# GpSimd computes the low parts of the first two weight pieces in each stage that begins with a norm

**Trace summary.** One profiled execution on the slowest core, in us unless ns is written; L12 is line 12 of the kernel. 1 busy time (PEld: TensorE's weight loads), 2 busy tenths in 40 slices (PEclk: granted clock), 3 DMA queues, 4 the chain that ended last, 5 costly groups with the idle time before them and its releaser, 6 DMA issues. The chain is left out here.

```text
span 1562.2 us, 23401 instructions
## 1 busy us (share of the span) xinstructions
PE 1443.9 (92%) x8807; PEld 1243.0 (80%) x8807; DVE 1157.0 (74%) x2067; ACT 847.6 (54%) x1612; POOL 0.2 (0%) x4
## 2 busy tenths in 40 slices
PE   3999998997989999989999898899997999999888
PEld 3888888996868888878887885788886988788766
DVE  6888788877679987798888666886668557636564
ACT  2545445553456454475444566655455666746663
POOL 0000000000000000000000000000000000000000
PEclk9999999998999999999999999999998999999999
DMA  9999876640046898559887151495555264445200
GB/s 370 352 314 343 302 232 219 213 136 1 1 148 239 290 341 293 198 198 327 295 294 247 57 196 41 151 314 196 196 181 170 87 218 160 111 139 160 80 1 28
DMA packets 197382, 306.16 MB, mean 196 GB/s; under 512 B 10551, under 2 KB 158998, under 8 KB 197270
## 3 DMA queue, kind: packets, MB, share of 16 engines
q1 hardware_dynamic: 196464, 304.40, 57.1%
q10 hardware_dynamic: 806, 0.26, 0.1%
HBM read 303.59 MB, written 1.05 MB: 195 GB/s over the span
## 5 line engine op out<-in xcount | busy, mean ns | idle before, releaser
L915 PE MATMUL bank<-u_hi_lo,w_hi 128*128 128x512 f32 x1344 | 472.7, 396 | 10.2 <-DVE arena L981 10.2
L914 PE MATMUL bank<-u_hi_lo,w_lo 128*128 128x256 f32 x1176 | 327.9, 279 | 0.0
L970 DVE TENSOR_TENSOR w_lo<-weight_ring,w_hi 128x1024 fp32r<-128x1024 f32 x264 | 308.0, 1219 | 17.8 <-ACT w_hi L940 17.1
L915 PEld LDWEIGHTS bank<-u_hi_lo,w_hi 128*128 128x128 f32 x1344 | 246.1, 188 | 62.7 <-DVE arena L981 14.5
L940 ACT CAST w_hi<-weight_ring 128x1024 fp32r<-128x1024 f32 x264 | 260.5, 1047 | 39.9 <-DMA weight_ring<-in_ffn_w_gate_dram 26.9
L914 PEld LDWEIGHTS bank<-u_hi_lo,w_lo 128*128 128x128 f32 x1176 | 221.7, 189 | 7.3
L837 PE MATMUL bank<-src_hi,wp_hi 128*128 128x256 f32 (+2 forms) x672 | 192.7, 301 | 2.2 <-ACT src_hi L434 1.7
L837 PE MATMUL bank<-src_hi,wp_lo 128*128 128x256 f32 (+2 forms) x672 | 181.8, 285 | 0.0
L837 PE MATMUL bank<-src_lo,wp_hi 128*128 128x256 f32 (+2 forms) x672 | 181.5, 285 | 0.0
L353 DVE SCALAR_TENSOR_TENSOR zT<-weight_ring,silu_c,zT 128x1024 f32<-128x1024 f32 x126 | 161.6, 1282 | 4.6 <-DMA weight_ring<-in_mod_w_dram 1.8
L2964 DVE TENSOR_TENSOR wp_lo<-weight_ring,wp_hi 128x1024 fp32r<-128x1024 f32 (+1 forms) x79 | 94.6, 1213 | 74.1 <-ACT wp_hi L2933 73.9
(11 more groups left out here) (382 smaller groups left out, 2308.7 us busy)
## 6 DMA issues: line engine op xcount, KB each, us to landing
weight_ring<-in_mod_w_dram SPq DMA_DIRECT2D x72, 1024.0 KB, 7.0
weight_ring<-in_ffn_w_gate_dram SPq DMA_DIRECT2D x44, 1024.0 KB, 5.9
weight_ring<-in_ffn_w_up_dram SPq DMA_DIRECT2D x44, 1024.0 KB, 5.5
weight_ring<-in_ffn_w_down_dram SPq DMA_DIRECT2D x44, 1024.0 KB, 8.4
weight_ring<-in_hyb_w_in_dram SPq DMA_DIRECT2D x16, 1024.0 KB, 8.2
weight_ring<-in_w_in_e_dram SPq DMA_DIRECT2D x16, 1024.0 KB, 8.0
weight_ring<-in_w_in_o_dram SPq DMA_DIRECT2D x13, 1024.0 KB, 5.2
weight_ring<-in_hyb_w_out_dram SPq DMA_DIRECT2D x4, 1024.0 KB, 5.0
```

What stands on the lines that cost most here:

```text
L914: nc.tensor.matmul(bank[:, 0:SEQ], w[1], u[:, 0:SEQ], start=False, stop=False, skip_group_check=True)
L915: last = nc.tensor.matmul(bank[:, :], w[0], u, start=kt == 0, stop=kt == KT - 1, skip_group_check=True)
L970: nc.vector.tensor_tensor(part_view(wl, n, part), raw, part_view(wh, n, part).bitcast(F32), ALU.subtract).then_inc(w_lo.sem, w_lo.up())
```

**Timings so far.**

- median of 3 runs: 1565.59 us
- the profiled execution: 1564.0 us, span 1562.2 us
- PE busy: 1443.9 us (92%)
- DVE busy: 1157.0 us (74%)
- ACT busy: 847.6 us (54%)
- POOL busy: 0.2 us (0%), 4 instructions
- TensorE clock granted, mean: 0.976 of full speed

**Reference program.**

```python
def swiglu(u, w_gate, w_up, w_down):
    return (jax.nn.silu(u @ w_gate) * (u @ w_up)) @ w_down

def adaln_sublayer(x, m, f, ln_g, ln_b):
    shift, scale, gate = m[:, None, 0], m[:, None, 1], m[:, None, 2]
    y = f(x * (1 + scale) + shift)
    return layer_norm(DEEPNORM_ALPHA * x + (1 + gate) * y, ln_g, ln_b)
```

**Patch.** In the seven stages with a norm head, GpSimd computes `raw - high` for the two weight pieces of the stage's first step. VectorE's call inside the head does nothing now, and behind the head VectorE waits until both are there (the count of the semaphore then goes on in order). In the stages with projections the ring's slot is freed by GpSimd's count. The feed-forward stage that opens the kernel is unchanged.

```diff
--- before.py
+++ after.py
@@ -959,12 +959,23 @@
                     nc.scalar.copy(hh[:, j % HELD, :], hf[:, j % 2, :]).then_inc(hh_ready.sem, hh_ready.up())
                 act.drain().then_inc(stage_done.sem, stage_done.up())
 
+            if m:
+                @block.gpsimd
+                def _(pool):
+                    head.begin(pool)
+                    for n, part, jj, tile, raw in steps[0]:
+                        pool.wait_ge(w_hi.sem, w_hi.base + n + 1)
+                        nc.gpsimd.tensor_tensor(part_view(wl, n, part), raw, part_view(wh, n, part).bitcast(F32),
+                                                ALU.subtract).then_inc(w_lo.sem, w_lo.up())
+
             @block.vector
             def _(dve):
                 head.early(dve)
                 head.begin(dve)
 
                 def split_lo(j, one=None):
+                    if m and j == 0:
+                        return
                     for n, part, jj, tile, raw in steps[j] if one is None else steps[j][one:one + 1]:
                         dve.wait_ge(w_hi.sem, w_hi.base + n + 1)
                         nc.vector.tensor_tensor(part_view(wl, n, part), raw, part_view(wh, n, part).bitcast(F32),
@@ -973,6 +984,8 @@
                             tile.free(w_lo)
 
                 head.dve(dve, split_lo, uh, ul)
+                if m:
+                    dve.wait_ge(w_lo.sem, w_lo.base + len(steps[0]))
                 for j in range(FT):
                     split_lo(j + 1)
                     dve.wait_ge(gate_half.sem, gate_half.base + j + 1)
@@ -1149,6 +1162,17 @@
                         act_post[j](act)
                 act.drain().then_inc(stage_done.sem, stage_done.up())
 
+            if head is not None:
+                @block.gpsimd
+                def _(pool):
+                    pool.wait_ge(stage_done.sem, stage_done.base)
+                    for n, ka, kb, tile in pieces[0]:
+                        pool.wait_ge(w_hi.sem, w_hi.base + n + 1)
+                        nc.gpsimd.tensor_tensor(view(wl, n, ka, kb, tile), tile.w[:, ka:kb, :],
+                                                view(wh, n, ka, kb, tile).bitcast(F32), ALU.subtract) \
+                            .then_inc(w_lo.sem, w_lo.up())
+                    pieces[0][0][3].free(w_lo)
+
             @block.vector
             def _(dve):
                 if head is not None:
@@ -1164,7 +1188,8 @@
                     tile.free(w_lo)
 
                 if head is not None:
-                    head.dve(dve, split_lo, sh, sl)
+                    head.dve(dve, lambda j: None, sh, sl)
+                    dve.wait_ge(w_lo.sem, w_lo.base + len(pieces[0]))
                 for i, (ca, cb) in enumerate(chunks if head is None else ()):
                     dve.wait_ge(act_hi.sem, act_hi.base + i + 1)
                     nc.vector.tensor_tensor(sl[:, ca:cb, :], chunk(i), sh[:, ca:cb, :].bitcast(F32),
```

**Estimate beforehand.** The prediction took TensorE, busy for 92% of the span, to bound the kernel. With no gain and 2.3 us of contention it summed 1565.6 + 2.3 = 1568 us, range 1558 to 1579.

**Effect.** Run time went up by 1.0%.

The changed kernel takes 1582.72 us (median of four runs, 1576.88 to 1585.3) against 1564.98 us for the kernel before (four runs, 1559.78 to 1573.0): 17.7 us slower by the medians. The ratio taken over the runs is 1.0104, 95% interval 1.0072 to 1.0136, which is 11 to 21 us. The profiled execution took 1583.89 us, with a span of 1582.1 us where it was 1562.2.

A forecast was written before the change was run, and what follows sets the result against it.

The forecast's parts named there:

- the gain is nothing: In each of seven norm heads, VectorE loses 2.36 us of work, almost none on the path, at most 0.18 us.
- GpSimd is fast enough: In each head, two GpSimd subtractions may take 3.3 us each, nearly three times VectorE's 1.18, with nothing late.
- the size and the place of the contention: During the normalising at 1002.84, shared memory access costs VectorE a third of 1.00 us: 0.3 us per head, 2.3 over seven.
- strongest way to slower: In seven heads VectorE is held during a GpSimd instruction, some 2.4 us each, 17 us, 1582 us; slower by over 1%: 0.06.

**Why the prediction was wrong.**

Seven of the eight stages open with a norm. A head is the time there from VectorE's first addition to TensorE's first product on the result.

**The main cause.** In the changed kernel a VectorE instruction is held until a GpSimd subtraction that is already running has ended, and it stands on the norm's path. The one-column mean takes 2.17 to 2.25 us instead of 0.16 in four of the heads; in the head with two norms in a row two instructions take 3.22 and 3.25 us instead of 1.28. TensorE's first product comes 14.2 us later over the seven heads, and the kernel is 17.7 us slower. The experiments ran on one chip, where the kernel before took 1563.11 us. With GpSimd's start put behind the normalising and all else as in the changed kernel, the time was 1568.63 us, with the mean back at 0.16 us. With one spare GpSimd subtraction per head added to the kernel before, it was 1576.22. With no GpSimd work, and VectorE delayed at the same places for about as long, it was 1579.07.

**Right: the gain is nothing.** The prediction said that VectorE's 2.36 us per head stood on no path, because ScalarE's scaling sets when TensorE begins. With GpSimd's start behind the normalising, so that nothing in the heads was held, the seven together took 80.3 us with VectorE's two subtractions gone and 80.5 before. In the last stage of the changed kernel, where nothing was held either, the first product came 12.04 us after the head's start, as before.

**Right: GpSimd is fast enough.** The prediction gave each subtraction 3.3 us; its own lines leave more, as the first may start 3.1 us before the second weight piece is ready. GpSimd took 2.35 to 2.52 us on 1024 columns, 2.0 to 2.1 times VectorE's 1.18, and TensorE never waited for one in the changed kernel. The Trainium skill, GPSIMD Engine Reference, Elementwise (3.1), has 1.96 for a two-input add of 2048 columns. These rows, for 1024, are close to it.

**Wrong: the size and the place of the contention.** The failing step was "if the shared access to memory costs VectorE a third of those 1.00 us, a head loses 0.3 us": 2.3 us over seven heads, where 14.2 were measured. It took contention for a share of speed and looked for it in the longest VectorE instruction on the path, the normalising. What happened is a hold, in length what is left of GpSimd's instruction when VectorE's starts, whatever VectorE's own size: a 0.16 us instruction lost 2.01 us. The place was wrong too. The first high part was ready at 1002.01 us in the trace of the kernel before, ahead of the mean at 1002.45, and the normalising began only at 1002.84. In the changed kernel's feed-forward heads the normalising itself kept its 1.00 us, because the hold had already been served. The Trainium skill, SBUF — State Buffer, "SBUF: two separate sides" and "Who interferes with whom", states just this: the pair of ports that the two engines share is an exclusive lock held for the whole instruction, and a GpSimd instruction that reads SBUF contends for it with VectorE instructions that have two SBUF inputs or run in a mode of two ports. The traces agree, with the 2.17 us ending within 0.01 us of GpSimd's instruction.

**Named, and thought unlikely.** The prediction's strongest way to slower was VectorE held while GpSimd runs, seven times 2.4 us, 1582 us, and slower by over 1% got a chance of 0.06. That mechanism is the one that acted. The measured 1582.72 us is that figure partly by luck: the loss is not seven times 2.4, but 1.6 to 2.4 us in each of five heads, 3.9 in the one with two norms, none in the last, and the rest outside the heads.

**What stays open.** How much of the loss lies outside the heads, and why. The 95% interval of the loss, 11 to 21 us, holds the heads' 14.2 us, so the other 3.5 are not clear of noise. The two profiled executions differ by 5.7 us outside the heads, and the two largest increases go with the granted clock and not with GpSimd's work. The long stretch behind the fifth stage's norm took 120.1 us before (clock 0.96) and 125.9 in the changed kernel (0.89). With the same GpSimd work and only the mean's instruction replaced, it took 117.9 (0.97). The last stage behind its norm took 200.1 us before (0.97) and 202.9 in the changed kernel (0.95). With VectorE delayed and no GpSimd work it took 202.1 (0.96). Whether TensorE's longer idle time in the heads lowers the clock is not shown: with VectorE delayed the heads were 14.0 us longer and the kernel 16.0, with an interval of 13 to 18. Of the 5.5 us left when GpSimd started behind the normalising, the next hold explains little. The source's first low part took 2.94 us instead of 0.69, but in that whole execution TensorE waited only 0.8 us for low weight parts; the cause of the rest stays open.

**What to carry to other kernels.**

Before work is given to GpSimd, list every VectorE instruction that may start while it runs, and mark those that read two SBUF tensors or are a wide tensor_scalar from SBUF to SBUF. Each can cost up to the whole GpSimd instruction, and of the first kind the one-column ones too. What counts is whether one of them is on the path, not how busy VectorE is. If the work must go there, start it where VectorE's next instructions are of the forms that ran unheld here, such as those that read PSUM; making the held instruction harmless only moves the hold to the next. With the mean computed from one tensor it took 0.21 us beside GpSimd, but the two normalising pairs behind it took 2.48 and 2.95 us instead of 1.00, and the kernel 1578.64 us.

**What the runs showed of the hardware.**

- A GpSimd float32 subtraction of 128x1024 takes 2.35 to 2.52 us, and 3.33 where a long VectorE instruction with two SBUF tensors is ahead of it; of 128x576 1.40 us alone and 1.80 us where a VectorE instruction with two SBUF tensors was running when it started.
- VectorE forms held until it ended: scalar_tensor_tensor with two SBUF tensors (2.17 for 0.16, 3.22 for 1.28), tensor_tensor with two SBUF tensors (2.94 for 0.69), tensor_scalar SBUF to SBUF on 512 columns (2.48 for 1.00, in pairs).
- VectorE forms that ran beside it at their length: the one-column tensor_scalar with a column operand (0.21), the tensor_scalar from PSUM (0.99 for two), the one-column reciprocal (0.15), and the scalar_tensor_tensor with one tensor in PSUM and one in SBUF (3.23 us for eight, 3.22 before).
- The hold goes both ways: beside the double norm two GpSimd instructions span 5.63 us, and 4.68 us in the last stage, where no VectorE instruction is in their way.
